# Picks read straight from PSUM, adaLN weights stored by output channel and summed along the row, and the query and key rotation on VectorE, in an eight-core retention and delta-rule block

## The chip, the cores and the metric

The kernel runs on the eight cores of one Trainium2 chip. Each core works alone: it has its own 256 tokens of the output (its "own" tokens) and computes for itself everything that they need of the earlier ones. The time is that of the slowest core, in microseconds of device time, as the median of several runs. Engines are named as in the profile: PE is TensorE (its weight loads are PEld), DVE VectorE, ACT ScalarE, POOL GpSimd, SP the queue that issues most DMAs.

## The reference, cut to what matters

One layer on x (1 x 2048 x 1024). A conditioning vector c gives six rows of 1024 numbers, shift, scale and gate for each half of the layer.

```python
mod = jax.nn.silu(c) @ ada_w[l] + ada_b[l]
shift_a, scale_a, gate_a, shift_m, scale_m, gate_m = jnp.split(mod, N_MOD, axis=-1)
h = modulate(rmsnorm(x, norm_mix_w[l]), shift_a, scale_a)
proj = (h @ w_in[l]).astype(f32)
mixed = token_mix(proj, ...)            # retention heads and gated delta heads, by chunks
x = x + gate_a[:, None, :] * (mixed @ w_out[l])
h = modulate(rmsnorm(x, norm_mlp_w[l]), shift_m, scale_m)
x = x + gate_m[:, None, :] * (jnp.square(jax.nn.relu(h @ w_ff1[l])) @ w_ff2[l])
return rmsnorm(x, norm_final_w)
```

In `token_mix` the retention heads rotate queries and keys (`x1 * cos - x2 * sin`, `x1 * sin + x2 * cos`), and the delta heads solve a unit triangular system for each chunk, `(I + beta * k k^T * decay) sol = rhs`.

## The kernel before, in words

Channels lie on the 128 partitions, tokens on the free axis. 2048 tokens are worked off in four blocks of 512 (`b`), and in each block four heads (`u`): 16 units `n`. The program is software-pipelined over 19 windows `w` of 24 slots `s`: in window `w` the dense projections of unit `w`, the inner products and the triangular inversion of unit `w - 1` (`unit_pe`, `unit_dve`, ...), the second half of the inversion of unit `w - 2` (`whole_...`) and the sequential state chain of unit `w - 3` (`chain_...`, `state_dve`) share the engines. Each engine's program is one list in order of slots; engines meet at semaphores alone, so an instruction that waits holds up everything behind it on its engine. Transfers of one DMA queue land in the order of their issue in this trace.

Dense products (`dense`) take float32 as a high and a low half and three matmuls: lines 547 to 549. A weight tile is loaded into `raw`, ACT copies its high half (line 885), POOL or, late in the program, DVE subtracts it for the low half (lines 1809, 1617).

The start: ACT squares x (line 950), POOL adds the eight squares (line 1880), PE sums over channels (line 582), POOL takes the power, PE spreads 1/rms over a PSUM bank (line 588), POOL multiplies x by it (line 1884). Meanwhile DVE makes silu(c) times the first third of `ada_w`: eight pieces of 128 input channels x 2048 outputs arrive, each is scaled by its partition's silu(c) and added up (lines 1606 and 1610), and PE sums over partitions with 16 products by a column of ones (line 824). From that come scale `A1` and shift `Bm`; ACT (line 960) and DVE (line 1696) modulate x in turns, ACT copies its high half (line 970), POOL and DVE make low halves (lines 1818, 1250). The first window's projection begins behind that.

The other two thirds of `ada_w` follow in 64 pieces of 128x512 (`late`), five in a window at slots 3, 4, 9, 15 and 20 (line 1466); each eight make a group, summed over partitions by four products on PE (line 702) and read by DVE (line 1472).

The inversion, slot 6 of `unit_dve`: `LT` is the product of a PSUM bank `bD` (k k^T) with the decay `Dm` (line 1367). Four picks take the 32x32 blocks of its diagonal, one for each 32 partitions (line 1372), into `Uc`; a reduction and a mask (lines 1375, 1376) make `rows8`, for which PE waits at slot 9 (line 647). POOL makes two level masks from `LT` (line 1847). Slots 10 to 13 invert on DVE in small steps, ending in a transpose (line 1396) that PE needs at slot 15 (line 561). In the state chain PE's lines 690, 693 and 696 alternate with DVE's lines 1443 and 1451 and ACT's 1066.

The last windows: in window 16 POOL rotates the own keys (slots 9 to 11) and the own queries (slots 21 to 23), three products of 128x1024 each (lines 1858 to 1863), while DVE convolves the own queries of the delta heads (`own_conv`, lines 1486 and 1489: one first tap and three further, 128x256).

Of the kernel before, what the change touches and what calls it, by code (L numbers as in the profile page):

```python
# [51 lines left out]
LATE_GROUPS = 4 * D // NT  # L52
LATE = LATE_GROUPS * KT
# [86 lines left out]
ADA_MOVES = (1, 2, 2, 1, 1, 1)  # L140
# [47 lines left out]
LATE_SUM, LATE_COL, LATE_ADD = (3, 4, 9, 15, 20), 3, 5  # L188
# [10 lines left out]
def late_group(w):  # L199

    whole = [sum(late_piece(v, s) is not None for v in range(w) for s in range(SLOTS)) // KT for w in (w - 1, w)]
    return whole[0] if whole[1] > whole[0] else None


LATE_END = max(w for w in range(WALK) if late_group(w) is not None)


# [3 lines left out]
ada0_slot0 ada1_slot1 ada2_slot2 ada3_slot3 ada4_slot4 ada5_slot5 ada_used ada_cols late0 late1 late_sum late_col late_done  # L211
silu_c host_consts wg_split mod_steps mod_ready late_ready
sq_ready sq_added colsum_ready ms_ready rstd_ready diag_ready row_ready row_copied xn_first xn_ready hf_ready hf_odd h_hi h_lo_even h_lo_odd
# [16 lines left out]
def build(nc, w_all, w_gate, ada_first, ada_late, mod_par, par, masks, quad, rmask, xT, xo, rope, rope_own, real, out):  # L230
    ctx = ExitStack()
    with ctx:
# [44 lines left out]
        modp = sb("modp", [P, 88])  # L277
# [50 lines left out]
        mod, adab = small[:, 0:48], modp[:, 8:56]  # L328
        ccol, scol = modp[:, 0:8], small[:, 48:56]
        nrm, gpar = modp[:, 56:80], modp[:, 80:88]  # L330
# [84 lines left out]
        def ada_slot(k):  # L415

            places = (mixA[:, 0:4, :], mixA[:, 4:8, :], mixB[:, 0:4, :], yk4[:, :, :], raw[:, 0:2, :],
                      late[:, :, :])
            return flat(places[k if k < 6 else k - 5])
# [3 lines left out]
        def _(e):  # L423
            e.dma_start(modp[:, :], mod_par).then_inc(S["mod_par_in"], 16)
            e.dma_start(realm, real).then_inc(S["mod_par_in"], 16)
            e.dma_start(xb[:, :, :], xT[0]).then_inc(S["x_in"], 16)
# [25 lines left out]
            for k in range(KT):  # L452
                if k >= 6:
                    e.wait_ge(S["ada_used"], k - 4)
                e.dma_start(ada_slot(k), ada_first[k]).then_inc(ADASEM[k if k < 6 else k - 5], 16)
            e.dma_start(wg[:, :, :], w_gate).then_inc(S["const_in"], 16)

            e.wait_ge(S["ada_used"], 5)
            for g in range(NRAW):
                load(g)  # L460
# [3 lines left out]
            e.wait_ge(S["ada_used"], 6)  # L464
            for i in range(2):
                e.dma_start(late[:, i, :], ada_late[i]).then_inc(LATESEM[i], 16)
            for i in range(2):
                e.dma_start(ropes[:, i, :, :, :], rope[i]).then_inc(ROPESEM[i], 16)
            e.dma_start(ropeT[:, :, :], rope_own).then_inc(S["mask_in"], 16)
            for g in range(NRAW, len(TILES)):  # L470
# [31 lines left out]
        def _(e):  # L502
# [75 lines left out]
            def column_sums(b):  # L578
                e.wait_ge(S["sq_added"], (KT - 1) * (b + 1))
                bC_free("ms_ready", b + 1)  # L580
                for t in range(SUB):
                    m = e.matmul(bC[:, 2 * t:2 * t + 2], sub(sqrow, t), ones[:, 0:2], start=True, stop=True)
                m.then_inc(S["colsum_ready"], 1)
# [114 lines left out]
            def late_columns(g):  # L698
                e.wait_ge(S["late_sum"], KT * (g + 1))
                bC_free("late_done", g + 1)  # L700
                for j in range(SUB):
                    m = e.matmul(bC[:, 2 * j:2 * j + 2], sub(late[:, 2 + g % 2, :], j), ones[:, 0:2], start=True, stop=True)
                m.then_inc(S["late_col"], 1)

            def each(bank, c, lhs, rhs, hs=range(HEADS)):

                for h in hs:
# [1362 lines left out]
```

## Time and profile before

| what | value |
|---|---|
| median of 3 runs | 1072.98 us (1072.84 to 1074.4) |
| the profiled execution | 1073.16 us |
| its span on the slowest core | 1071.3 us (cores: 1065.1 to 1071.3) |
| PE busy | 942.4 us (88%) |
| DVE busy | 727.6 us (68%) |
| ACT busy | 504.0 us (47%) |
| POOL busy | 320.0 us (30%) |

The span runs from the first to the last instruction of the slowest core; busy time is the union of an engine's instructions. Matmuls are pipelined, so a busy PE is not PE at its peak. The granted clock is the share of TensorE's full clock that the chip allowed: 1.00 is 2.4 GHz and 0.50 is 1.2 GHz, and a stretch shows the mean.

### The profile page before, as it was taken

The page shows a single profiled execution, that of the slowest core. Times are in us where ns is not written, and L with a number is a line of the kernel's source. Part 1 is how long each engine was busy: PE and PEld are TensorE (multiplying, and loading weights), DVE is VectorE, ACT ScalarE, POOL GpSimd, SP SyncE. Part 2 cuts the span into 40 slices and gives each one's busy share as a digit, 9 for nine tenths or more (in the row PEclk, how much of TensorE's full clock was granted, in tenths as well). Part 3 has the DMA queues.
Part 4 walks back from the last instruction along what each step waited for, and adds up shares of the span by engine and source line. Part 5 has one row for each costly group of instructions (what it writes and reads, how often), then busy time and mean ns, then how long its engine had stood idle before and what let it go on. Part 6 is the DMA issues. An engine that isn't in the chain of part 4 may idle for free. (4 is left out here: it accounts for less than half of the span.)

```text
span 1071.3 us, 17362 instructions; the slowest of 8 cores (1065.1 to 1071.3 us)
## 1 busy us (share of the span) xinstructions
PE 942.4 (88%) x6052; PEld 834.4 (78%) x6052; DVE 727.6 (68%) x1602; ACT 504.0 (47%) x1259; POOL 320.0 (30%) x239
## 2 busy tenths in 40 slices
PE   0477899899999999999999999996788979999997
PEld 0356678678788788788788888786788879999997
DVE  3667867678759678678578566657675666666664
ACT  2145444663552662643663444463434455555552
POOL 4763333230100120101131111215424434444441
PEclk9998799999999999999999999998999989999999
DMA  8786665545344436434434433211122425555551
GB/s 276 249 254 240 204 189 185 197 131 213 128 133 144 138 129 216 158 112 144 136 129 153 135 103 115 79 60 60 62 78 98 136 92 187 172 180 177 164 189 66
DMA packets 63990, 160.93 MB, mean 150 GB/s; under 512 B 5792, under 2 KB 7072, under 8 KB 62240
## 3 DMA queue, kind: packets, MB, share of 16 engines
q1 hardware_dynamic: 53968, 141.99, 40.1%
q10 hardware_dynamic: 9936, 17.83, 5.4%
q8 instruction: 49, 0.80, 0.3%
q14 instruction: 37, 0.30, 0.1%
HBM read 141.98 MB, written 17.83 MB: 149 GB/s over the span
## 5 line engine op out<-in xcount | busy, mean ns | idle before, releaser
L547 PE MATMUL acc<-hT,w 128*128 128x512 f32 (+2 forms) x960 | 359.0, 374 | 15.2 <-POOL hT L1818 7.9
L549 PE MATMUL acc<-hT,w 128*128 128x512 f32 (+2 forms) x960 | 333.3, 347 | 0.0
L548 PE MATMUL acc<-hT,w 128*128 128x512 f32 (+2 forms) x960 | 333.0, 347 | 0.0
L1809 POOL TENSOR_TENSOR w<-raw,w 128x512 fp32r<-128x512 f32 x120 | 161.7, 1350 | 268.5 <-ACT w L885 268.5
L547 PEld LDWEIGHTS acc<-hT,w 128*128 128x128 f32 x960 | 187.3, 195 | 32.3 <-issue 12.8
L549 PEld LDWEIGHTS acc<-hT,w 128*128 128x128 f32 x960 | 186.1, 194 | 22.9
L548 PEld LDWEIGHTS acc<-hT,w 128*128 128x128 f32 x960 | 187.5, 195 | 13.9 <-issue 0.7
L885 ACT ACTIVATE w<-raw 128x512 fp32r<-128x512 f32 x208 | 128.4, 626 | 47.3 <-PE acc L549 41.4
L1847 POOL TENSOR_TENSOR mixA<-mixA,consts 128x512 f32<-128x512 f32 x32 | 43.7, 1367 | 168.5 <-PE pm L555 89.8
L1321 DVE SCALAR_TENSOR_TENSOR yc<-pg,para,yc 128x512 f32<-128x512 f32 x96 | 79.2, 825 | 0.4
L561 PEld LDWEIGHTS pm<-compact,mixA 128*128 128x128 f32 x512 | 67.4, 196 | 13.8 <-DVE compact L1399 6.3
L547 PE MATMUL acc<-hid,w 128*128 128x256 f32 x256 | 73.8, 288 | 2.7 <-DVE xb L1652 1.8
L1617 DVE TENSOR_TENSOR w<-raw,w 128x512 fp32r<-128x512 f32 x88 | 67.7, 769 | 10.8 <-ACT w L885 10.8
L548 PE MATMUL acc<-hid,w 128*128 128x256 f32 x256 | 72.4, 283 | 0.0
L549 PE MATMUL acc<-hid,w 128*128 128x256 f32 x256 | 72.3, 282 | 0.0
L1451 DVE SCALAR_TENSOR_TENSOR states<-states,eg,pm 128x128 f32<-128x128 f32 x52 | 17.9, 345 | 76.5 <-PE pm L696 76.5
L561 PE MATMUL pm<-compact,mixA 128*128 128x32 f32 x512 | 65.8, 273 | 4.6 <-DVE compact L1396 2.4
L1837 POOL TENSOR_TENSOR small<-small 128x4 f32<-128x4 f32 x16 | 16.1, 1007 | 165.2 <-DVE small L1350 165.2
L1066 ACT ACTIVATE rz<-pm,small 128x128 f32<-128x128 f32 x56 | 21.0, 374 | 89.1 <-PE pm L693 88.7
L555 PE MATMUL pm<-mixA,X 128*128 128x128 f32 x384 | 53.8, 285 | 0.0
L547 PEld LDWEIGHTS acc<-hid,w 128*128 128x128 f32 x256 | 48.9, 191 | 5.2 <-issue 5.2
L555 PEld LDWEIGHTS pm<-mixA,X 128*128 128x128 f32 x384 | 51.0, 198 | 2.5
(259 smaller groups left out, 1700.9 us busy)
## 6 DMA issues: line engine op xcount, KB each, us to landing
raw<-in_w_all SPq DMA_DIRECT2D x104, 512.0 KB, 3.7
w<-w_split SPq DMA_DIRECT2D x96, 512.0 KB, 3.9
w_split<-w SPq DMA_DIRECT2D x32, 512.0 KB, 6.2
late<-in_ada_late ACTq DMA_DIRECT2D x62, 256.0 KB, 3.3
xb<-in_xT SPq DMA_DIRECT2D x4, 2048.0 KB, 10.8
mixA<-in_ada_first SPq DMA_DIRECT2D x3, 1024.0 KB, 14.2
mixB<-in_ada_first SPq DMA_DIRECT2D x2, 1024.0 KB, 15.3
yk<-in_ada_first SPq DMA_DIRECT2D x1, 1024.0 KB, 20.8
```

The source lines that it names most:

```text
L547: e.matmul(bank, whi, x[:, 0, :], start=first, stop=False)
L548: e.matmul(bank, whi, x[:, 1, :], start=False, stop=False)
L549: m = e.matmul(bank, wlo, x[:, 0, :], start=False, stop=last)
L555: m = e.matmul(sub(bank, t), sub(lhs, t), sub(rhs, t), start=True, stop=True)
L561: m = e.matmul(qsub(bank, t), sub(lhs, t), rhs[:, t, :], start=True, stop=True)
L885: e.activation(w2[:, 0, local % HALVES, :], raw[:, tile % NRAW, local % 2 * NT:(local % 2 + 1) * NT], ACT.Copy).then_inc(S["w_hi"], 1)
L1066: e.activation(z_of(n, t), fTR, ACT.Copy, scale=bnk(n)[:, t:t + 1]).then_inc(S["z_ready"], 1)
L1321: ins = e.scalar_tensor_tensor(out=y, in0=pg[:, i, j:j + NT], scalar=cw[:, j:j + 1], in1=y, op0=ALU.mult, op1=ALU.add)
L1451: e.scalar_tensor_tensor(out=s_gdn(n, t + 1) if t + 1 < SUB else s_gdn(n, 0), in0=s_gdn(n, t), scalar=grown(n, 2)[:, t:t + 1], in1=fUpd, o ...
L1617: e.tensor_tensor(w2[:, 1, local % HALVES, :], raw[:, tile % NRAW, local % 2 * NT:(local % 2 + 1) * NT], w2[:, 0, local % HALVES, :].bitca ...
L1809: e.tensor_tensor(w2[:, 1, local % HALVES, :], raw[:, tile % NRAW, local % 2 * NT:(local % 2 + 1) * NT], w2[:, 0, local % HALVES, :].bitca ...
L1847: e.tensor_tensor(by_sub(LM[i]), by_sub(LT), over_subs(level[i]), ALU.mult).then_inc(S["level_mask"], 1)
```

## The change

Three edits that share a file.

1. The picks read `bD` and `Dm` themselves; one further product masks them all at once, and `LT` is made behind the reduction and its mask.
2. `ada_w` is stored transposed, a row for each output channel, and silu(c) stands as a row `crow` on every partition (0.5 * c * (1 + tanh(c/2)), with a tanh of 128x1024 on ACT). One instruction multiplies a 128x1024 piece by `crow` and sums along the row: 16 in the start, in the order scale, shift for each of the eight channel groups, each followed by the one column of `A1` or `Bm` that it gives; 32 later, three in a window. The sums over partitions on PE go. With them changes the order of the start: PE sums the eight squares instead of POOL's adds (64 instructions in place of 8), the products by 1/rms are three on DVE (from PSUM) and five on POOL, ACT alone modulates, group by group, and DVE's low halves stand between its sums. SP issues the row of c ahead of x, and the first weight tile and the gate weights ahead of the `ada_w` pieces.
3. The rotation of window 16 goes from POOL to DVE, at the same slots, and the first `own_conv` from slot 9 to slot 14.

```diff
-LATE_SUM, LATE_COL, LATE_ADD = (3, 4, 9, 15, 20), 3, 5
+LATE_SUM = (3, 9, 20)
...
+            def first_sums():
+                bC_free("ms_ready", 1)
+                for j in range(KT):
+                    e.wait_ge(S["sq_ready"], j + 1)
+                    for t in range(SUB):
+                        m = e.matmul(pm[:, t, 0:2], sub(first_square(j), t), ones[:, 0:2], start=j == 0, stop=j == KT - 1)
                 m.then_inc(S["colsum_ready"], 1)
...
-            for half in range(2):
-                e.wait_ge(S["ada_used"], KT + half)
-                for j in range(8 * half, 8 * half + 8):
-                    m = e.matmul(bF[:, 2 * j:2 * j + 2], sub(ada_slot(0), j), ones[:, 0:2], start=True, stop=True)
-            m.then_inc(S["ada_cols"], 1)
...
-                    if s == LATE_COL and late_group(w) is not None:
-                        late_columns(late_group(w))
...
-                    e.wait_ge(S["level_mask"], 2 * n)
-                    e.tensor_tensor(LT, bD, Dm, ALU.mult).then_inc(S["lt_ready"], 1)
-                    e.wait_ge(S["lt_ready"], n + 1)
 
                     for q in range(QUADS):
                         rows = slice(q * QB, (q + 1) * QB)
-                        m = mark(e.tensor_tensor(Uc[rows], by_quad(LT)[rows, :, q, :],
-                                                 above8[rows].unsqueeze(1).to_broadcast([QB, SUB, QB]), ALU.mult))
+                        m = mark(e.tensor_tensor(Uc[rows], by_quad(bD)[rows, :, q, :], by_quad(Dm)[rows, :, q, :],
+                                                 ALU.mult))
                     after(m)
+                    after(mark(e.tensor_tensor(Uc, Uc, above8.unsqueeze(1).to_broadcast([P, SUB, QB]), ALU.mult)))
...
+                    e.wait_ge(S["level_mask"], 2 * n)
+                    e.tensor_tensor(LT, bD, Dm, ALU.mult).then_inc(S["lt_ready"], 1)
...
+            def ada_sum(i):
+
+                j, shift = divmod(i, 2)
+                at = j if shift else KT + j
+                piece = ada_slot(i)
+                e.wait_ge(ADASEM[i % ADA_RING], 16 * (i // ADA_RING + 1))
+                e.tensor_tensor_reduce(out=piece, in0=piece, in1=crow, scale=0.5, scalar=adab[:, at:at + 1], op0=ALU.mult,
+                                       op1=ALU.add, accum_out=mod[:, at:at + 1]).then_inc(S["ada_used"], 1)
+                e.wait_ge(S["ada_used"], i + 1)
+                if shift:
+                    e.tensor_scalar(Bm[:, :, j], realm, mod[:, j:j + 1], None, ALU.mult).then_inc(S["mod_ready"], 1)
...
+            for i in range(2 * KT):
+                ada_sum(i)
+                if i == 3:
                     mean_squares(0)
+                if i == 5:
                     diagonal(0)
...
+                if i == 8:
+                    e.wait_ge(S["row_copied"], 1)
+                    for j in range(HEAD):
+                        e.tensor_tensor(xb[:, j, :], xb[:, j, :], bC, ALU.mult).then_inc(S["xn_head"], 1)
+                if i in (11, 13, 15):
+                    h_low(0, i - 10)
+                if i == 6:
+                    e.wait_ge(S["wg_split"], 3)
...
+                    if w == UNITS and 9 <= s < 12:
+                        rotate_own(rkown[:, :, :], s - 9, 2, "rk_rot")
+                    if w == UNITS and 21 <= s < 24:
+                        rotate_own(rq, s - 21, 4, "rq_rot")
                     if w == UNITS:
-                        if s == 9:
+                        if s == 14:
                             own_conv(0)
```

How the instructions stand on DVE in slot 6 of window 1, first in the kernel before (`mixA` holds LT and the reduction's mask product, `compact` is Uc, `fold` the small blocks, `quads` constant masks, `mixB` Dm and the rotated keys, `pm` PSUM):

```order
L1367 TENSOR_TENSOR mixA<-pm,mixB 128x512
L1372 TENSOR_TENSOR compact<-mixA,quads 32x128 x4
L1375 TENSOR_REDUCE fold<-compact 128x32
L1376 TENSOR_TENSOR mixA<-fold,quads 128x256
L1379 COPY fold<-quads 128x32
L1232 TENSOR_TENSOR dg<-dg,sqp 128x512
L1411 SCALAR_TENSOR_TENSOR mixB<-pm,ropes 128x4x64
```

And the same place in the changed kernel:

```order
L1370 TENSOR_TENSOR compact<-pm,mixB 32x128 x4
L1373 TENSOR_TENSOR compact<-compact,quads 128x128
L1374 TENSOR_REDUCE fold<-compact 128x32
L1375 TENSOR_TENSOR mixA<-fold,quads 128x256
L1378 COPY fold<-quads 128x32
L1380 TENSOR_TENSOR mixA<-pm,mixB 128x512
L1232 TENSOR_TENSOR dg<-dg,sqp 128x512
L1412 SCALAR_TENSOR_TENSOR mixB<-pm,ropes 128x4x64
```

LT, which was first, is sixth; the picks are first and read PSUM, and one 128x128 product is new.

The second half of DVE's start, behind the diagonal of 1/rms, in the kernel before (`mixA` is the running sum, `small` holds silu(c) and the results):

```order
L1241 TENSOR_TENSOR dg<-consts,small 128x512
L1610 SCALAR_TENSOR_TENSOR mixA<-raw,small,mixA 128x2048
L1610 SCALAR_TENSOR_TENSOR mixA<-late,small,mixA 128x2048
L1610 SCALAR_TENSOR_TENSOR mixA<-mixA,small 128x2048
L1610 SCALAR_TENSOR_TENSOR mixA<-mixB,small,mixA 128x1024 x2
L1684 TENSOR_TENSOR small<-pm,modp 128x16
L1686 TENSOR_TENSOR small<-small 128x64
L1688 SCALAR_TENSOR_TENSOR small<-small,modp 128x8
L1696 TENSOR_SCALAR xb<-xb,small 128x256 x8
L1698 TENSOR_TENSOR wgs<-wg,wgs 128x8x8
L1250 TENSOR_TENSOR hT<-xb,hT 128x512 x4
```

In the changed kernel, from sum 7 to sum 10 (an ISA row of 128x1024 is the product-and-sum, the ISA row of 128x1 behind it reads the sum out):

```order
L1609 ISA mixA,small<-mixA,crow,modp 128x1024
L1609 ISA small 128x1
L1613 TENSOR_SCALAR small<-small 128x8
L1609 ISA mixA,small<-mixA,crow,modp 128x1024
L1609 ISA small 128x1
L1615 SCALAR_TENSOR_TENSOR small<-small,modp 128x1
L1687 TENSOR_TENSOR xb<-xb,pm 128x512 x3
L1609 ISA mixA,small<-mixA,crow,modp 128x1024
L1609 ISA small 128x1
L1613 TENSOR_SCALAR small<-small 128x8
L1609 ISA mixB,small<-mixB,crow,modp 128x1024
L1609 ISA small 128x1
```

What was a run of five long sums and then the modulation is now a row of shorter sums, with the x products and the low halves between them.

Window 16 on DVE, from the rotation of the unit's keys on, before (`yc` is the own convolution, `late` in this place the delta state):

```order
L1417 TENSOR_TENSOR mixB<-mixB 128x512
L1486 TENSOR_SCALAR yc<-pg,para 128x256
L1489 SCALAR_TENSOR_TENSOR yc<-pg,para,yc 128x256 x3
L1385 TENSOR_TENSOR fold<-pm,fold 128x4x7
L1387 TENSOR_TENSOR fold<-fold 128x4x7
L1385 TENSOR_TENSOR fold<-pm,fold 128x4x6
L1387 TENSOR_TENSOR fold<-fold 128x4x6
L1617 TENSOR_TENSOR w<-raw,w 128x512
```

And now, from the first rotation product to the state product of the chain (line 1452, formerly 1451):

```order
L1475 TENSOR_TENSOR rsw<-rsw,ropeT 128x1024
L1386 TENSOR_TENSOR fold<-pm,fold 128x4x7
L1388 TENSOR_TENSOR fold<-fold 128x4x7
L1386 TENSOR_TENSOR fold<-pm,fold 128x4x6
L1388 TENSOR_TENSOR fold<-fold 128x4x6
L1622 TENSOR_TENSOR w<-raw,w 128x512
L1477 TENSOR_TENSOR rkown<-rkown,ropeT 128x1024
L1386 TENSOR_TENSOR fold<-pm,fold 128x4x5
L1388 TENSOR_TENSOR fold<-fold 128x4x5
L1386 TENSOR_TENSOR fold<-pm,fold 128x4x4
L1388 TENSOR_TENSOR fold<-fold 128x4x4
L1452 SCALAR_TENSOR_TENSOR late<-states,eg,pm 128x128
```

The convolution's four taps have left the place ahead of the inversion and the state product, and two of the rotation's three products stand there.

## Rows read from the trace of the kernel before

**Rows 1.** Busy time by stretch: us, five engines' busy us (instructions), granted clock, DMA share, GB/s.

```profile
98.00:710.00 612.00, 581.62 (x3366) 492.18 (x3364) 440.83 (x1135) 305.31 (x846) 111.05 (x88) 0.98 0.45 147
...
110.00:135.00 25.00, 20.37 (x77) 16.77 (x76) 20.85 (x49) 9.60 (x23) 7.70 (x7) 0.73 0.56 192
...
726.00:746.00 20.00, 11.58 (x67) 10.71 (x66) 18.08 (x37) 5.35 (x9) 11.59 (x6) 0.74 0.19 63
```

**Rows 2.** Timeline of the start: start us, busy us, instruction, count, idle before and its releaser.

```profile
12.24 0.63 ACT L950 ACTIVATE dg<-xb 128x512 f32<-128x512 f32 x1 [7.81 <-DMA xb<-in_xT]
...
28.33 1.83 PE L582 MATMUL pm<-consts,dg 128*128 128x2 f32 x8 [28.33 <-POOL dg L1880]
...
37.18 15.58 POOL L1884 TENSOR_TENSOR xb<-xb,th 128x512 f32<-128x512 f32 x8 [3.56 <-ACT th L1094]
...
42.43 4.31 DVE L1610 SCALAR_TENSOR_TENSOR mixA<-mixB,small,mixA 128x1024 f32<-128x1024 f32 x2
...
44.59 6.99 PE L824 MATMUL pm<-consts,mixA 128*128 128x2 f32 x32 [8.12 <-DVE mixA L1610]
...
54.09 1.09 ACT L960 ACTIVATE xb<-xb,small 128x256 f32<-128x256 f32 x2 [5.22 <-DVEq L1691]
...
59.16 0.77 PE L547 MATMUL acc<-hT,w 128*128 128x512 f32 x1 [7.59 <-POOL hT L1818]
...
69.14 0.60 ACT L903 ACTIVATE pg<-acc 128x512 f32<-128x512 f32 x1 [3.94 <-PE acc L549]
```

**Rows 3.** Window 0: a line of its timeline, and PE's wait behind it (total, times, longest).

```profile
78.11 0.75 DVE L1466 SCALAR_TENSOR_TENSOR late<-late,small 128x512 f32<-128x512 f32 x1 [1.86 <-DMA late<-in_ada_late]
...
PE pm L566 <- DVE th L1328: 6.3, 1, 6.3
```

**Rows 4.** PE's waits around the inversion over the whole span, and unit 5's timeline.

```profile
PE pm L647 <- DVE mixA L1376: 13.2, 13, 2.2
...
PE pm L561 <- DVE compact L1396: 2.4, 1, 2.4
...
321.03 0.69 DVE L1367 TENSOR_TENSOR mixA<-pm,mixB 128x512 f32<-128x512 f32 x1
321.75 2.21 DVE L1372 TENSOR_TENSOR compact<-mixA,quads 32x128 f32<-32x128 f32 x4
...
321.79 1.38 POOL L1847 TENSOR_TENSOR mixA<-mixA,consts 128x512 f32<-128x512 f32 x1 [6.18 <-DVE mixA L1367]
...
324.90 0.70 PE L647 MATMUL pm<-mixA,consts 128*128 128x256 f32 x2 [0.47 <-DVE mixA L1376]
```

**Rows 5.** DVE's durations: picks (ns min/median/max), then groups by form (busy us, mean ns).

```profile
L1372 DVE TENSOR_TENSOR compact<-mixA,quads x64: 278/289/1402, 107.6 to 726.1; 32x128 f32<-32x128 f32 x64
...
L1414 DVE TENSOR_TENSOR mixB<-pm,ropes 128x512 f32<-128x512 f32 x16 | 10.9, 680 | 0.0
...
L1328 DVE SCALAR_TENSOR_TENSOR th<-th,yc 128x1024 f32<-128x1024 f32 x1 | 1.2, 1220 | 0.0
...
L1472 DVE TENSOR_TENSOR small<-pm,modp 128x4 f32<-128x4 f32 x8 | 1.3, 159 | 4.0 <-PE pm L702 4.0
```

**Rows 6.** Timeline of PE: one of the eight groups of late column products.

```profile
146.49 0.95 PE L702 MATMUL pm<-consts,late 128*128 128x2 f32 x8
```

**Rows 7.** Timeline of windows 16 and 17: own convolution, rotation of the queries, state chain.

```profile
731.37 2.46 DVE L1486 TENSOR_SCALAR yc<-pg,para 128x256 f32<-128x256 f32 x1
733.86 5.34 DVE L1489 SCALAR_TENSOR_TENSOR yc<-pg,para,yc 128x256 f32<-128x256 f32 x3
...
741.60 0.79 PE L690 MATMUL pm<-late,yk 128*128 128x128 f32 x2 [6.54 <-DVE late L1451]
...
755.39 2.37 POOL L1858 TENSOR_TENSOR rsw<-rsw,ropeT 128x1024 f32<-128x1024 f32 x1 [0.94 <-ACT rsw L1072]
...
766.40 0.80 PE L693 MATMUL pm<-rz,U 128*128 128x128 f32 x2 [5.13 <-DVE rz L1443]
...
786.10 2.46 DVE L1489 SCALAR_TENSOR_TENSOR yc<-pg,para,yc 128x256 f32<-128x256 f32 x3
```

More of the change, by code:

```diff
@@ L51 @@
 E8 = 8
[L52 to L53 removed]
+ADA_RING = 6
+HEAD = 3
+LATE = 4 * D // P
 GSTEPS = 21
@@ L196, in late_piece @@
     return i if i < LATE else None
[L199 to L205, printed above, removed]
+LATE_END = max(w for w in range(WALK) for s in range(SLOTS) if late_piece(w, s) is not None)
 SEMAPHORES = """
@@ L450, in fetch @@
                         SLOTSEM[local % HALVES], 16)
[L452 to L459, printed above, removed]
+            load(0)
+            e.dma_start(wg[:, :, :], w_gate).then_inc(S["wg_in"], 16)
+            for i in range(2 * KT):
+                if i >= ADA_RING:
+                    e.wait_ge(S["ada_used"], i - ADA_RING + 1)
+                e.dma_start(ada_slot(i), ada_first[i]).then_inc(ADASEM[i % ADA_RING], 16)
+            for g in range(1, NRAW):
                 load(g)
@@ L1235, in mean_squares @@
                 e.wait_ge(S["colsum_ready"], b + 1)
-                e.tensor_scalar(ms, bC[:, 0:2 * SUB:2], 1.0 / D, EPS, ALU.mult, ALU.add).then_inc(S["ms_ready"], 1)
+                sums = bC[:, 0:2 * SUB:2] if b else pm[:, 0:SUB, 0:1].rearrange("p t c -> p (t c)")
+                e.tensor_scalar(ms, sums, 1.0 / D, EPS, ALU.mult, ALU.add).then_inc(S["ms_ready"], 1)
             def diagonal(b):
@@ L1668, in _ @@
             e.tensor_scalar(negA, negA, -1.0, None, ALU.mult).then_inc(S["silu_c"], 1)
[L1669 removed]
+            e.scalar_tensor_tensor(out=crow, in0=flat(yc[:, :, :]), scalar=one, in1=crow, op0=ALU.add,
+                                   op1=ALU.mult).then_inc(S["silu_c"], 1)
             e.wait_ge(S["silu_c"], 4)
[L1671 to L1672 removed]
             e.wait_ge(S["mod_par_in"], 32)
[L1674 removed]
@@ L1702, in _ @@
+            h_low(0, KT - 1)
             for w in range(WALK):
                 b, u = divmod(w, HEADS)
-                if u == 0 and b < NB:
-                    for j in range(1 if b == 0 else KT // 2 + 1, KT, 2):
+                if u == 0 and 0 < b < NB:
+                    for j in range(KT // 2 + 1, KT, 2):
                         h_low(b, j)
@@ L1711, in _ @@
                 for s in range(SLOTS):
-                    if s == LATE_ADD and late_group(w) is not None:
-                        late_mod(late_group(w))
+                    if w == 0 and s == 8:
+                        e.wait_ge(S["par_in"], 48)
                     if 3 <= w:
@@ L1893, in _ @@
                         h_low(b, j)
+                if w == 0:
+                    for local in range(2, LEAD):
+                        lo(local)
                 for s in range(SLOTS):
+                    if w == 0 and s == 8:
+                        e.wait_ge(S["par_in"], 48)
                     for d in steps(w, s):
```

203 lines of the change are left out of this document (79 added, 124 removed).

## The prediction, made before the changed kernel was run

> **What bounds the kernel now.** I read the busy time by stretch first, to see which engine fills the middle. Between 98 and 710 us TensorE is busy 581.6 of 612 us, VectorE 440.8 [rows 1]: TensorE's own work bounds this stretch, 30.4 us of idling is on top, and everything taken from its queue there counts in full. Outside it, TensorE starts its first projection matmul only at 59.16, and waits in the tail. So a change can win by an earlier start, fewer TensorE instructions, or fewer of its waits.
>
> Next the granted clock of the same stretches. It is 0.73 in 110 to 135 us and 0.74 in 726 to 746 us, and both hold long waits of TensorE: 2.4 us for unit 0's inversion in the first, 6.54 us for a state product in the second [rows 1, 4, 7]. 25 us x 0.27 = 6.8 us and 20 x 0.26 = 5.2 us are what the lower level takes if all of TensorE's time there scales.
>
> Then the timeline of the start [rows 2]. x lands at 12.24; four column sums are over at 28.33 + 1.83 = 30.2; the products x * 1/rms run on GpSimd from 37.18 to 52.8; the last two conditioning sums on VectorE end at 42.43 + 4.31 = 46.7, 16 column products on TensorE take 6.99 us more, and only then (54.09) does ScalarE modulate the first group of x. TensorE starts at 59.16 and the first tile is evacuated at 69.14. After the first window TensorE waits 6.3 us for VectorE's value half [rows 3].
>
> Last the chain of waits and a window from the middle, for unit 5 [rows 4, 5]: the product LT at 321.03, the four picks, the reduction, and TensorE's product with the block mask at 324.90 after a wait. These waits add up to 13.2 us over 13 units, 2.2 at most. The inversion that follows is waited for once, in unit 0; elsewhere it ends before TensorE needs it.
>
> **The change, part by part.**
>
> *Picks.* A pick takes 0.28 us when free and up to 1.40 [rows 5]: GpSimd's level mask, which LT releases, starts beside them, and the four take 2.21 us in this unit [rows 4]. A product with one operand in PSUM keeps 680 ns for 128x512 in the mean of 16, with GpSimd at work beside some. The new chain is four picks from PSUM (the trace has none from PSUM; the free picks' 0.28 us stand for them, they overlap in part, and 4 x 0.28 bounds them), one more product over as many columns, 0.28 us, then reduction and mask as before. LT's 0.69 and 2.21 us (2.96 from start to start) become about 1.3, so the mask product comes 1.6 us earlier here, and 3 us where several picks collide. LT moves behind it, still on VectorE's path to the inversion, and GpSimd's mask later by some 2.5 us: it has until slot 15, ten us on. So the wait itself, 13.2 us, can go whole; what stays is what TensorE meets next. VectorE's own work up to the end of the inversion shrinks by only about 1 us a unit, and unit 0 has no slack. I keep 5 of the 13.2 us for that: -8 us, bounds 0 and -13.
>
> *Column products dropped.* Eight groups of four products each leave TensorE's queue: one lasts 0.95 us, its last 0.15 or so beside the next matmul [rows 6]. 8 x 0.80 = -6.4 us, on the busy engine, certain to the extent that TensorE bounds there: bounds -4 and -7.6 (0.95 each).
>
> *Late sums.* 64 products of 128x512 become 32 product-and-sums of 128x1024. The trace has no such instruction. The nearest row is the 128x1024 product-and-add with both sources in SBUF, 1.22 us [rows 5]; two of 128x1024 beside GpSimd took 4.31 us, 2.15 each [rows 2]. I take 1.22 plus a read-out of the sum like a small 128x4 instruction, 0.16 us [rows 5]: 1.38 us against two of 0.75 [rows 3], so VectorE's total stays. But the block at slot 9 stands directly in front of the inversion, 0.63 us longer than before: at most 11 windows x 0.63 = +7 us, at least 0; I take +2. One wait goes: in window 0 VectorE stood 1.86 us for the third piece's DMA behind the 2 MB of x [rows 3]; at slot 9 it now needs the second, loaded long before.
>
> *The start.* c as a row (0.5 MB) now goes ahead of x: at x's rate (2 MB by 12.24) x lands some 2 us later. GpSimd's seven adds go, but TensorE sums all eight squares: 64 instructions at 1.83/8 = 0.23 us, 14.6 us from about 14.9, so 29.5 instead of 30.2. The chain through power, diagonal and row is then where it was, and the row is copied at 37 to 38. By then VectorE has done seven of 16 sums: it stood for the column sums behind sum 3 and for ScalarE's three small copies behind sum 6, and all later sums are queued behind both waits. Left are nine sums, three products of x from PSUM and four low halves, these seven at 0.68 each = 4.8 us [rows 5]. A sum with read-out and one small follow-up is 1.22 + 0.33 = 1.55 us alone, 2.15 + 0.33 = 2.5 beside GpSimd, which has five products and the even low halves. So the last sum ends between 38 + 4.8 - 0.7 + 14 = 56 and 64.6; I take 60. Then group 7: two modulations and a copy on ScalarE, 1.09 + 0.63 us (as long as the square) [rows 2], a low half of 0.68, and its three matmuls, 1.3 us: first tile done at 63.7, where before its evacuation began at 69.14. The other groups are consumed as they come: the first is multiplied behind sum 8, near 38 + 2 x 2.5 + 0.7 = 44, and with 1.7 us on ScalarE and a low half on GpSimd behind its five products TensorE starts near 48 instead of 59.16. It is at the slow pace when the first tile ends, which costs about 1 us more than before: 5.4 - 1, -4 us. GpSimd's weight halves for the second tile come after ScalarE's third and fourth copy, 1.5 us behind; that cover is thin. At the end of the window TensorE waits for VectorE anyway (6.3 us), and VectorE gains the 1.86 us wait and one product of 0.75: in all window 1 begins 6.5 us earlier, bounds 0 and -12.
>
> *Rotation.* GpSimd rotates keys and then queries, three products each, the first of the queries' 2.37 us [rows 7]. Beside the keys' set VectorE's own convolution takes 2.46 + 5.34 = 7.8 us; three of its four taps take 2.46 us when free, so 3.3 bounds the four. The state product stands behind it, and TensorE waits 6.54 us for that, then 5.13 us in the next window behind the second set. On VectorE a 128x1024 product is 1.22 us [rows 5]. Two of them stand ahead of the state product in the first case, and the convolution moves behind the inversion: 7.8 - 2.4 = 5.4 us earlier. In the second case three products (3.7 us, from the swap's end at 755.3) a weight half (0.7, like another 128x512 product) and a free convolution (3.3) end near 763, where TensorE goes on at 766.4: 3 us. Together -8 us, bounds -3 and -11.
>
> *Clock.* Where the waits shrink, I let half of the 12 us above come back, less a little as the waits don't vanish: -5, bounds 0 and -10.
>
> The sum is made against the profiled execution's 1073.16 us (span 1071.3, 1.9 around it; the median of the runs is 0.2 lower): 1073.2 - 8 - 6.4 + 2 - 6.5 - 8 - 5 = 1041.3, so **1041 us**.
>
> The Trainium skill has a rule against the sums: its Vector Engine (DVE) Microarchitecture Reference, § 7, says that a two-source instruction of the scalar-tensor-tensor shape with both sources in SBUF and not bf16 runs at half throughput. The 128x1024 row of 1.22 us is such an instruction; against 0.75 for 128x512 it shows 0.92 ns for each further column and no halving, but no row here shows one that also accumulates. By the row the sum is 1041 us, by the rule the second rival's 1055.
>
> **The rivals.**
>
> *The waits only move.* TensorE comes earlier to slot 15, the state products and the clock's low stretches stay. For it: unit 0 is waited for there already, and VectorE's chain is hardly shorter. Against: no other unit is. Without the terms for picks and clock: 1041 + 13 = 1054 us. Chance 0.2.
>
> *The product-and-sum runs at half rate.* Twice 0.92 ns for each of 1024 columns and the 0.28 us that is left over make 2.16 us instead of 1.22. At the start nine sums on the path add 0.94 each, +8.5 us; in the windows the 11 blocks in front of the inversion add 10, half of it absorbed: 1041 + 14 = 1055 us. The rule named above is this case. Chance 0.12.
>
> *Slower.* The same half rate with VectorE nowhere able to absorb it: all 32 late sums hold up TensorE through VectorE's in-order queue, +30 us, and at the start GpSimd's products alternate with the sums, +14: 1041 + 44 = 1085 us. It decides from about 0.7 us extra on the path for each of the 48 sums, since the other terms give 32. VectorE is idle 28% of the middle, which speaks against it. Chance 0.03.
>
> *The start gives nothing.* Sums at 2.5 us to the end and the weight halves late: 1047.5 us. Chance 0.1, inside the main case's range.
>
> **How the numbers follow.** The main case has 0.65 with the last rival counted in it, 1033 to 1049. The range reaches over the first two rivals: 1031 to 1058. A measurement of this kernel can tell about 0.2%, 2 us, from no change; all cases but the slower one lie far below: faster 0.95, same 0.02, slower 0.03.
>
> **What would show it.** Picks: the four under 1 us together, no level mask beside them, and TensorE's waits for the mask product near nothing; else the chain was not this. Start: TensorE's first projection matmul near 48, first evacuation near 64, window 1 beginning 6 us earlier. Sums: 1.2 to 1.4 us alone, about 2.2 beside GpSimd. Rotation: the waits of 6.5 and 5.1 us below 3. Clock: the two stretches above 0.85. The prediction is wrong if the sums take over 1.9 us alone, if waits for the inversion in slot 15 grow to 10 us, or if the first tile ends after 67.

## The result, and the profile after

The changed kernel takes 1059.63 us (median of 4 runs, 1055.73 to 1060.39) beside 1073.33 for the kernel before in the same session: a ratio of 0.9864, 95% interval 0.9838 to 0.9889. That is faster by 1.4%, where 3% were forecast: about 14 us of 32, and outside the range. In the later sessions some cores, mostly a pair, often ran at a lower granted clock for a stretch after about 760 us, so the times below are medians of the runs that were free of it, with their number behind them; the conditioning kernel, which had no such run, is compared by its other cores, and such cores are left out of the last column of the table below. For the kernel before, which ran in every session, that median is 1073.65 (12 runs, 1072.75 to 1075.14); the changed kernel ran in the first session alone.

The head of the page, of the profiled execution (1060.39 us):

```profile
span 1058.6 us, 17190 instructions; the slowest of 8 cores (1049.4 to 1058.6 us)
...
PE 943.4 (89%) x6012; PEld 833.7 (79%) x6012; DVE 714.5 (67%) x1645; ACT 507.4 (48%) x1267; POOL 286.1 (27%) x223
```

TensorE is as busy as before (942.4 us), so busy time does not tell what changed. The next view is where the lead over the kernel before grew and shrank: the start of every projection matmul of line 547 in both traces, median over the eight cores, after minus before (us):

```
                     1st matmul  window 1  its 3rd tile  window 4  window 8  window 10  window 16  feed-forward
changed                 -9.6       -3.1        +0.3        +1.4      +0.7      +2.0       -4.8       -14.0
picks alone             +0.1       -0.4        -0.8        +0.7      -0.8      +0.1       -3.2        -1.5
rotation alone          +0.2        0.0        -0.2        -0.5      -0.8      -0.8       -0.9        -8.9
conditioning alone     -10.1       -3.5        -0.7        +1.1      +2.5      +4.4       +0.9        +1.8
late sums moved         -9.8       -3.4        -0.6        -0.2      -4.0      -5.4      -10.7       -20.1
that, and x later      -10.1       -3.2        -4.9        -3.9      -7.5      -9.0      -14.8       -22.0
```

(Each row is one profiled execution; the lower rows are the experiments.) In the first row the start's 9.6 us are down to 3.1 when window 1 begins and gone two weight tiles later; up to window 10 another 1.7 us are lost, from there to window 16 6.8 are won, and 9.2 in the tail.

The timeline of the start, which answers to [rows 2]:

```profile
15.05 2.19 ACT L941 ACTIVATE yk<-xb 128x512 f32<-128x512 f32 x4 [6.55 <-DMA xb<-in_xT]
...
15.82 6.96 PE L590 MATMUL pm<-consts,yk 128*128 128x2 f32 x32 [15.82 <-ACT yk L941]
...
36.98 8.10 POOL L1866 TENSOR_TENSOR xb<-xb,th 128x512 f32<-128x512 f32 x5 [3.46 <-ACT th L1095]
...
41.60 2.36 DVE L1609 CUSTOM_DVE_ANT_0 mixA<-mixA,crow,modp 128x1024 f32<-128x1024 f32 x1
...
49.35 0.76 PE L547 MATMUL acc<-hT,w 128*128 128x512 f32 x1 [13.09 <-POOL hT L1816]
...
57.91 1.28 DVE L1609 CUSTOM_DVE_ANT_0 mixA<-mixA,crow,modp 128x1024 f32<-128x1024 f32 x1
...
59.31 2.38 DVE L1609 CUSTOM_DVE_ANT_0 mixA<-mixA,crow,modp 128x1024 f32<-128x1024 f32 x1
...
65.75 0.50 PE L547 MATMUL acc<-hT,w 128*128 128x512 f32 x1 [0.19 <-POOL w L1807]
...
67.25 0.60 ACT L897 ACTIVATE pg<-acc 128x512 f32<-128x512 f32 x1 [1.36 <-DVE small L1461]
```

The steps are the predicted ones, each one to two us late: first matmul 49.35 (48 forecast), last sum over at 61.7 (60), second tile begun at 65.75 (first tile done 63.7). Then comes what was not forecast. Windows at the end of window 0 (PE, PEld, DVE, ACT, POOL busy us, granted clock, DMA share, GB/s), after:

```profile
84.00:98.00 14.00, 4.03 (x20) 3.12 (x18) 5.32 (x17) 3.78 (x11) 1.48 (x2) 0.77 1.01 290
98.00:110.00 12.00, 10.35 (x36) 8.94 (x37) 5.99 (x12) 7.63 (x21) 4.62 (x4) 0.55 1.00 336
98.00:710.00 612.00, 582.49 (x3343) 493.15 (x3344) 430.81 (x1148) 308.98 (x857) 116.89 (x91) 0.97 0.46 150
110.00:135.00 25.00, 21.07 (x99) 17.62 (x97) 22.29 (x50) 11.80 (x29) 9.36 (x7) 0.86 0.64 217
726.00:746.00 20.00, 16.29 (x137) 15.75 (x136) 16.06 (x38) 7.84 (x16) 5.00 (x4) 1.00 0.24 80
```

and before:

```profile
84.00:98.00 14.00, 7.68 (x37) 6.27 (x36) 10.99 (x31) 6.23 (x15) 3.57 (x3) 0.84 0.64 229
98.00:110.00 12.00, 12.00 (x62) 10.18 (x61) 7.26 (x13) 10.01 (x27) 5.28 (x5) 0.90 0.67 209
```

In 84 to 98 us every engine of the changed kernel works less than half of the time, and only the DMA engines are full. TensorE's clock on this core falls behind that (0.55, so mostly 1.2 GHz, where before it had 0.90), which is why the better 0.86 in 110 to 135 [rows 1] is no gain here: the low stretch lies earlier. (On the other seven cores 98 to 110 us have 0.66 to 0.87, and 0.64 to 0.87 before.) What stands is read from the timeline of 94 to 100 us, after:

```profile
94.22 0.63 ACT L879 ACTIVATE w<-raw 128x512 fp32r<-128x512 f32 x1 [12.12 <-DMA w_split<-w]
...
98.26 1.34 DVE L1329 SCALAR_TENSOR_TENSOR th<-th,yc 128x512 f32<-128x512 f32 x1 [8.70 <-ACT th L988]
...
99.65 0.69 PE L566 MATMUL pm<-consts,th 128*128 128x128 f32 x2 [11.63 <-DVE th L1329]
```

ScalarE's next copy of a weight half needs a place that is free once the half in it has been written out to memory; it waits 12.12 us for that, and a tanh behind it in its queue, a VectorE product and TensorE wait in turn. TensorE's 6.3 us [rows 3] became 11.6 (over the eight cores 7.0 to 11.6, before 4.4 to 6.9). From 89.6 to 94.2 us no engine of this core computes. The write-out that ScalarE waits for was issued at 73.06 us and landed at 94.12. Why the write-out is late is seen on SyncE's queue (total, times, longest) and in the transfers of 60 to 110 us (number, KB, median us to landing):

```profile
SPq L458 <- DVE small L1609: 34.6, 10, 10.0
```

```profile
w_split<-w SPq DMA_DIRECT2D x14, 512.0 KB, 10.7
...
xb<-in_xT SPq DMA_DIRECT2D x1, 2048.0 KB, 18.9
```

where the kernel before had

```profile
w_split<-w SPq DMA_DIRECT2D x11, 512.0 KB, 7.3
...
xb<-in_xT SPq DMA_DIRECT2D x1, 2048.0 KB, 11.4
```

The ring of six half-megabyte places makes SyncE wait ten times for a sum, and ten loads that wait for nothing stand behind these waits: they land at 55.7 to 65.3 us where before they had landed by 51.8. So in window 0 the DMA engines are still full when the next block's 2 MB of x is issued, and the write-outs stand behind it. The Trainium skill, HBM Reference, "Specifications (TRN2)", gives a core about 358 GB/s when both cores of a pair stream. The traces are near that: 290 and 336 GB/s here at a DMA share of 1.0, and 361 in a kernel below.

In the middle, the waits of TensorE from 60 to 700 us, after (total, times, longest), which answer to [rows 4]:

```profile
PE pm L698 <- DVE states L1452: 8.5, 5, 2.5
PE pm L561 <- DVE compact L1397: 7.3, 2, 3.9
...
PE pm L655 <- DVE mixA L1375: 0.6, 2, 0.4
```

and unit 5's picks with the mask product:

```profile
321.72 1.24 DVE L1370 TENSOR_TENSOR compact<-pm,mixB 32x128 f32<-32x128 f32 x4
322.99 0.29 DVE L1373 TENSOR_TENSOR compact<-compact,quads 128x128 f32<-128x128 f32 x1
```

The picks do what the change says: 1.24 us for four instead of 2.21 (not quite the "under 1 us together" that was to tell), and the wait for the mask product falls from 13.2 to 0.6 us over the whole span. But slot 15 goes from 2.4 to 7.3. In unit 4 the states are waited for longer. Its rows after, and before:

```profile
285.89 1.28 DVE L1461 CUSTOM_DVE_ANT_0 late<-late,crow,modp 128x1024 f32<-128x1024 f32 x1
287.10 0.08 DVE L1461 DVE_READ_ACCUMULATOR2_ANT small<- 128x1 f32 x1
...
291.93 0.49 PE L698 MATMUL pm<-states,yk 128*128 128x128 f32 x2 [2.53 <-DVE states L1452]
```

```profile
285.90 0.74 DVE L1466 SCALAR_TENSOR_TENSOR late<-late,small 128x512 f32<-128x512 f32 x1
...
291.27 0.68 PE L690 MATMUL pm<-states,yk 128*128 128x128 f32 x2 [1.85 <-DVE states L1451]
```

VectorE comes to slot 9 at the same time in both. The late sum there is 0.62 us longer, read-out included (1.36 to 0.74), and TensorE's wait 0.68; in unit 8 it grows by as much, from 1.85 to 2.53 us again. What the granted clock does behind it is shown with the late-slots experiment.

The tail, after, which answers to [rows 7]:

```profile
728.95 1.21 DVE L1477 TENSOR_TENSOR rkown<-rkown,ropeT 128x1024 f32<-128x1024 f32 x1
...
731.19 0.49 PE L698 MATMUL pm<-late,yk 128*128 128x128 f32 x2 [3.02 <-DVE late L1452]
...
735.24 2.42 DVE L1491 SCALAR_TENSOR_TENSOR yc<-pg,para,yc 128x256 f32<-128x256 f32 x3
...
752.48 0.49 PE L701 MATMUL pm<-rz,U 128*128 128x128 f32 x2 [2.22 <-DVE rz L1444]
```

The waits of 6.54 and 5.13 us are now 3.02 and 2.22, and three taps of the convolution take 2.42 us instead of 5.34.

### The profile page after: what moved, and what is told of

The parts are those of the page before. It is cut to its first block and busy times, and to the rows that moved or that the text cites. A ratio compares the mean times of both kernels' runs of the same rounds, so it can differ in the third digit from the quotient of the medians.

```text
span 1058.6 us, 17190 instructions; the slowest of 8 cores (1049.4 to 1058.6 us)
## 1 busy us (share of the span) xinstructions
PE 943.4 (89%) x6012; PEld 833.7 (79%) x6012; DVE 714.5 (67%) x1645; ACT 507.4 (48%) x1267; POOL 286.1 (27%) x223
## 5 line engine op out<-in xcount | busy, mean ns | idle before, releaser
L547 PE MATMUL acc<-hT,w 128*128 128x512 f32 (+2 forms) x960 | 360.1, 375 | 25.6 <-POOL hT L1816 13.2
L993 ACT ACTIVATE mixA<-pm 32x128 f32<-32x128 f32 x64 | 17.2, 269 | 75.2 <-PE pm L561 74.6
## 6 DMA issues: line engine op xcount, KB each, us to landing
late<-in_ada_late SPq DMA_DIRECT2D x2, 512.0 KB, 10.1
```

The lines of the kernel that those rows point to most:

```text
L547: e.matmul(bank, whi, x[:, 0, :], start=first, stop=False)
```

## The experiments

**Each part by itself.** Three kernels: before with the picks alone, before with the rotation alone, and the changed kernel with both undone.

> The kernel before with the picks part alone. Theory 'early units move, late units gain': in units 0 to 2 the 2 us waits at the mask product come back as waits at slot 15 and at state products, since VectorE's chain to the inversion is no shorter; the half-microsecond waits of the ten other units go: -3 to -5 us, 1068 to 1070. Rival 'the waits vanish' (the prediction's own term): -8 or more, 1065 or less. Rival 'all waits only move': 1072 to 1074.

> The kernel before with the rotation part alone. In the profile of the changed kernel TensorE's lead grows by 7.7 us between the starts of windows 16 and 18. Theory 'the rotation gives what the prediction said, clock included little': -7 to -9 us, 1064 to 1066. Rival 'it needs the picks beside it': -3 us or less, 1070 or more.

> The changed kernel with picks and rotation undone, so that only the conditioning part is left. Theory 'the start is lost to transfers': first projection matmul near 49, but window 1 no earlier than before, and TensorE waits some 11 us for the value half behind ScalarE's wait for the write-out of a split weight; the columns that are gone pay against longer late sums: 0 to -3 us, 1070 to 1073. Rival 'conditioning gives its -11 and the parts are in each other's way': 1062 to 1065.

Picks alone: 1072.16 us (6 runs), -1.5. Up to window 10 nothing, then 3.3 us of lead by window 16, as the first theory has it; but half of that is given back where GpSimd still rotates. Core 0's waits in 684 to 790 us there:

```profile
PE pm L690 <- DVE late L1451: 10.3, 2, 8.7
```

The state product that waited 6.5 us on this core of the kernel before waits 8.7: TensorE comes earlier to a chain that is not earlier. So in the whole time the rival "all waits only move" is nearer than -3 to -5.

Rotation alone: 1065.87 us (3 runs), -7.8, as expected, with no need of the other parts.

Conditioning alone: the mean span of 40 core records is 1068.6 us beside 1068.3 (110 records) before, and the ratio on record is 1.0028 (0.9996 to 1.0060): no gain. By its landmarks 10.1 us are won at the first matmul and 0.7 are left in window 1, and from there to window 10 it loses 5.1 us, although the column products are gone. Nothing of the -11 for it is there.

The three add up to about -9, the change has -14. The table shows where: picks and conditioning lose 1.7 and 0.9 us of lead between window 16 and the feed-forward when GpSimd rotates; with the rotation on VectorE the tail gives 8.0 by itself and 9.2 beside them. That is 3.8 of the 5 us.

**The transfers of window 0.** Two edits, apart:

```diff
             for i in range(2 * KT):
...
                 e.dma_start(ada_slot(i), ada_first[i]).then_inc(ADASEM[i % ADA_RING], 16)
-            for g in range(1, NRAW):
-                load(g)
...
+                if i == 11:
+                    for g in range(1, NRAW):
+                        load(g)
...
-                if g % (4 * HEADS) == 4 and b + 1 < NB:
+                if g % (4 * HEADS) == 6 and b + 1 < NB:
```

> The changed kernel with ten loads (two weight tiles, masks, parameters, two late pieces, rope) moved in SyncE's queue from behind the 16th first-conditioning load to behind the 12th, so that they stand behind fewer waits for a free place of the ring. Theory 'transfers': they land by about 45 us instead of 65, the write-outs of window 0 no longer queue, ScalarE's 12.1 us wait falls below 5, window 1 starts 5 to 8 us earlier and the 17 us at the lower clock shrink: 1050 to 1055. Rival 'VectorE and GpSimd': the low halves and the late sums of window 0 hold TensorE up whatever the transfers do: 1058 to 1062. Rival '2 MB of x': the next block's load alone blocks the write-outs: 1057 to 1061, wait still near 12.

> The changed kernel with the 2 MB load of the second block of x moved in SyncE's queue from behind weight tile 4 to behind weight tile 6, so that the write-outs of split weights 4 to 7 stand ahead of it. The moved loads of the run before gave only about 2 us, and ScalarE's wait for a write-out stayed near 10 us. Theory 'x stands in front of the write-out': the write-out that took 21 us from issue to landing lands some 7 us (2 MB at 290 GB/s) earlier, ScalarE's 12.1 us wait falls below 5, TensorE's 11.6 us wait below 5, window 1 starts 5 to 8 us earlier: 1051 to 1055. Rival 'all bytes have to pass anyway': x then comes too late for window 1's squares, the wait moves there: 1057 to 1061.

Early loads: 1057.52 us (5 runs), 2.1 under the changed kernel and in the range of the rival that names x; the changed kernel's own four runs spread over more than that (1055.73 to 1060.39). The loads landed at 39.6 to 48.2 us, yet x still took 18 us to land and ScalarE still waited 9.9. Their place was a small part of the cause: the first theory, as sized, falls.

x later: 1061.13 us (5 runs), no gain in the time. But the theory's place was right. TensorE's wait is

```profile
PE pm L566 <- DVE th L1329: 4.4, 1, 4.4
```

instead of 11.6 (4.3 to 5.4 over the cores), and the third tile of window 1 comes at -5.1 instead of +0.3. The lead is lost later, at the third and fourth block (-3.8 in window 4, +0.6 in window 6; -0.6 in window 8, +4.2 in window 10): the edit moved x there too, and TensorE's waits for ScalarE's `rz` grew from 4.7 to 15.1 us. What the rival says of x coming too late holds for those blocks, not for the second.

```diff
+                if i in (12, 15):
+                    g = 3 + i // 15
+                    load(g)
+                    save(g - NRAW)
...
-            e.wait_ge(S["ada_used"], 2 * KT)
...
+                        if b == 0 and j < 4:
+                            lo(2 + j // 2)
```

> The changed kernel with the ten loads moved as in the early-loads run, and with weight tiles 3 and 4, the first four write-outs and the halves of weight tile 1 before the end of the first conditioning sums, so that 3 MB more pass while the transfers are idle (52 to 62 us in the early-loads run). Theory 'window 0 is a stage of transfers that starts too late': its transfers end 8 to 10 us earlier, TensorE's wait at the end of window 0 falls below 4: 1049 to 1053. Rival 'the order behind x': the write-out that is waited for still stands behind x: 1055 to 1058.

Early write-outs: 1056.23 us (5 runs), not 1049 to 1053 but in the range of the rival. The rival's mechanism did not hold, though: TensorE's wait falls to 4.4 us too, but window 1 now begins 0.9 us earlier than before instead of 3.1. The likely reason is the weight halves that were moved forward on ScalarE and GpSimd, ahead of the first tiles' work; that was not tried apart.

**The late sums.** No late sum at slot 9 in the windows whose VectorE also has the next block's squares or products:

```diff
-LATE_SUM = (3, 9, 20)
+LATE_SUM = [(3, 20) if w % 4 in (1, 2) else (3, 9, 20) for w in range(WALK)]
```

> The changed kernel with no late sum at slot 9 in windows 1, 2 (and 5, 6, 9, 10), where VectorE also adds the next block's squares or multiplies it; the last sums move to windows 11 and 12. Theory 'the 0.6 us by which the product-and-sum is longer stands in front of the inversion and the state step': TensorE's waits of 3.9 and 3.3 us at slot 15 of units 0 and 1 and of 2.53 us for the states of units 4 and 8 each fall by 0.7 to 1.3 us, and low-clock spells of 3.4 us with them: 4 to 8 us, 1052 to 1056. Rival 'VectorE catches up elsewhere': less than 1.5 us, 1058 to 1060.

1053.14 us (5 runs), 6.5 under the changed kernel; the rival falls. In the table the loss up to window 10 turns into 4.8 us of gain. Clock and waits agree. The stretch of unit 8, 445 to 465 us, in the kernel before, in the changed one and in this one:

```profile
445.00:465.00 20.00, 17.11 (x102) 14.22 (x102) 18.56 (x50) 7.91 (x20) 2.57 (x2) 1.00 0.37 122
```

```profile
445.00:465.00 20.00, 16.80 (x91) 14.22 (x90) 17.37 (x47) 6.36 (x16) 2.94 (x2) 0.91 0.36 121
```

```profile
445.00:465.00 20.00, 18.57 (x123) 16.34 (x122) 16.15 (x41) 7.73 (x21) 3.01 (x2) 1.00 0.32 107
```

All eight cores show these values: 1.00, 0.91 and 1.00. Unit 4's stretch, 280 to 300 us, shows 0.91 on all cores of the changed kernel and 1.00 on all of this one, but the kernel before had 0.91 on two of its cores already (one is the core whose rows stand above) and 1.00 on six. And the waits at slot 15 and for the states of this kernel:

```profile
PE pm L698 <- DVE states L1452: 7.5, 6, 1.5
...
PE pm L561 <- DVE compact L1397: 5.5, 2, 2.9
```

> The changed kernel with the three edits of these runs together. If start and middle are apart from each other, their gains add: 1042 to 1049. If the middle's waits only take over what the start gives, it is no better than the best single one: 1050 to 1053.

All together: 1060.32 us (5 runs). The sum missed, and its landmarks say why: it holds both x in every block (-1.4 in window 4, +1.1 in window 6) and the slower first tiles.

```diff
-                if g % (4 * HEADS) == 4 and b + 1 < NB:
+                if g % (4 * HEADS) == (4 if b else 6) and b + 1 < NB:
```

> The late-slots kernel (1053.1 us in its undisturbed runs) with the load of x moved behind weight tile 6 for the second block alone. In the run with x moved in every block window 1 began 5.4 us earlier than in the changed kernel, and the lead was lost near 284 and 470 us, where the third and fourth block's x comes. Theory 'start and middle are apart': the 5 us add to the late slots' 6.5: 1046 to 1049. Rival 'the lead of window 1 is taken up by the next wait for VectorE': 1051 to 1054.

> The kernel of the run before it with the ten loads moved as in the early-loads run (2 us there). Theory 'window 0 is a stage of transfers': with x out of the way the 2 us that the loads brought come on top or less of it: 1044 to 1048. Rival 'one wait, two cures': no gain over the run before it, within 1 us.

With x later for the second block alone, on top of the late slots: 1047.53 us (3 runs), 12 us under the changed kernel, 26 under the kernel before, and, with the next one, the best of all. Start and middle add. Core 0, end of window 0:

```profile
84.00:98.00 14.00, 9.53 (x44) 7.86 (x43) 9.92 (x22) 7.70 (x21) 5.00 (x4) 0.88 1.03 303
98.00:110.00 12.00, 10.81 (x57) 8.84 (x56) 8.46 (x18) 9.21 (x23) 5.75 (x5) 1.00 1.05 361
```

The DMA engines are as full as in the changed kernel, but in another order, and TensorE works 9.53 us in 84 to 98 us, where the changed kernel's eight cores have 4.0 to 7.0. The ten loads bring nothing on top (1047.57, 2 runs): one wait, two cures.

**What picks and columns are worth.**

> The late-slots kernel with the picks undone. Theory 'VectorE's chain to the inversion is the limit in the units where it also carries squares, products and late sums; elsewhere the picks pay': picks are worth 4 to 6 us here (1.6 alone, 5.7 up to the start of window 16 beside the conditioning part): 1057 to 1059. Rival 'they are worth the prediction's 8': 1061 or more. Rival 'as alone': 1054 to 1056.

```diff
-                for j in range(SUB):
-                    m = e.matmul(bC[:, 2 * j:2 * j + 2], sub(late[:, 2 + g % 2, :], j), ...)
+                m = e.matmul(bC[:, 0:2], sub(late[:, 2 + g % 2, :], 0), ...)
```

> The kernel before with three of the four column products of each of the eight late groups left out (the late conditioning columns are then wrong), so 24 fewer small products on TensorE and nothing else. Theory 'TensorE bounds the middle, each product off its queue counts': three quarters of the prediction's 6.4 us, 4 to 5.5 us, 1068 to 1069.5. Rival 'VectorE's waits give the beat': TensorE only comes earlier to its waits, less than 2 us, 1071.5 or more.

Late slots without picks: 1056.47 us (3 runs), so the picks bring 3.3 there, 5.1 of lead by window 16; between the theory's 4 to 6 and "as alone", and less than half of 8. The mask product's wait is back:

```profile
PE pm L655 <- DVE mixA L1377: 9.2, 12, 1.5
```

Columns: this is the kernel before without three of the four products of each late group. 1072.57 us (5 runs), -1.1, and 2.5 us of lead at window 16. The rival is right in the time: three quarters of the columns give a quarter of what they were to give. The price of a product was right: the time from a group's start to the next matmul falls from 0.81 to 0.14 us, which takes 5.4 us off the queue in eight groups. But the rival's cause is not seen: the listed waits of core 0 in the middle add up to 26.6 us in both kernels. The granted clock of that core in 160 to 210 us is 0.97 here and 1.00 in the kernel before, which is some 1.5 us as an estimate (50 us x 0.03).

## Why the prediction was wrong

By the table, the start was to give 6.5 us and has given nothing at window 1's third tile; picks, columns and late sums were to give 12.4 together and give 5.1 from there to window 16; rotation and clock were to give 13, and the tail gives 9.2.

**The start failed.** "At the end of the window TensorE waits for VectorE anyway ... in all window 1 begins 6.5 us earlier." The first steps came within about 2 us of the forecast, and 3.1 us reached window 1. There VectorE was not the end of the wait: it stood for ScalarE, ScalarE for a write-out, and that for its turn behind 2 MB of x. The prediction followed each engine's queue through the start but not SyncE's: with TensorE ahead, window 0 asks for the same megabytes in less time, and the loads begin later. Moving x past two tiles brings 4 to 5 us back by window 1's third tile, and 5.6 in the time when it is done for the second block alone; that is shown. The ring's waits, the first theory after the result, are worth about 2 us alone and nothing with x moved.

**The late sums were mis-sized.** Price and place were right: 1.36 us with read-out (1.38 forecast), in front of the inversion, 0.62 longer each. What failed is "at most 11 windows x 0.63 = +7 us, at least 0; I take +2". The conditioning kernel loses 5.1 us from window 1's third tile to window 10, although the columns, worth about one by there, are gone; so the term is some +6 as an estimate, near its upper bound. In units 4 and 8 the wait grows by all of the excess, and in unit 8 the clock's low stretch behind it comes on top. Taking six of the eleven sums out of slot 9 gives 6.5 us, where six times the excess is 3.7 and six whole sums are 8.2: it takes away more than the excess, as the kernel before had a sum at that place too.

**The columns were mis-sized.** -6.4 was "certain to the extent that TensorE bounds there". Three quarters of them bring 1.1 us; scaled, 1.5, and 3.3 by window 16. This was tried on the kernel before, not beside the other parts. A span that is 95% busy does not say that every product off the queue counts: 5.4 us came off, and 2.5 of lead were left.

**The picks were mis-sized.** The wait named went whole (13.2 to 0.6). Of the 8 us, 1.5 came alone and 3.3 once the late sums were out of the way. In units 0 and 1 the 2.1 us waits stand at slot 15 again (3.9 and 3.3 us; before 2.4 in unit 0, and in unit 1 none there but 1.2 at the next step of an inversion); what TensorE meets next is the end of VectorE's chain to the inversion. That is the rival "the waits only move", for the units where it matters most; the 5 us kept for it were too few.

**The rotation was right.** -8 forecast, -7.8 alone, 9.2 of lead in the tail of the changed kernel; the waits are 3.0 and 2.2, around the 3 that was to tell. The two waits shrink by 6.4 us together; the 7.8 and 9.2 hold whatever the clock gave back there as well, which the prediction booked apart.

**The clock** came back in the tail (726 to 746 us: 1.00, and 0.83 to 1.00 over the cores, where before it was 0.74 to 0.83). For the inversion of unit 0 the prediction read one core: 110 to 135 us had 0.73 on core 1, but 0.86 to 0.93 on the other seven, and it has 0.86 to 0.93 now on all eight. So the sign "above 0.85" came true and nothing was won by it.

**The rival of half rate** did not come. By the rule of the Trainium skill, Vector Engine (DVE) Microarchitecture Reference, § 7, and the prediction's rows the product-and-sum would take 2.16 us; the trace does not agree, with 1.26 to 1.30 us in 42 of 48. The trace names the instruction a custom one, not the scalar-tensor-tensor shape of that rule, so an accumulating instruction of that shape is still untried.

What stays open: why the picks and conditioning kernels lose 1.7 and 0.9 us in the tail is read from one wait and the clock's rows, and was not tried by itself; nor is it settled where the rest of the 5.4 us goes that the columns took off TensorE's queue.

## What to carry to other kernels

When an edit lets an engine start a stage earlier, list the bytes that the stage must move and who stands behind them in the issuing queue: a large load ahead of a small write-out is a wait for every engine that reuses the buffer. A longer instruction costs at least its whole excess in the windows where its engine is the one that is waited for, so choose its place window by window. Read the clock's stretches on all cores before pricing one of them. Price a removed wait by the next wait on the same engine, not by its own length.

## What the hardware showed that was not expected

The product-and-sum of 128x1024 takes 1.26 to 1.30 us with a read-out of 0.08, little more than the plain product-and-add (1.22 us); the six long ones (1.87 to 2.38 us) all ran beside a GpSimd instruction. Its small follow-ups of 0.16 to 0.23 us took 1.1 us seven times in the start. Two of them, each with the GpSimd instruction that was running when it began:

```profile
19.91 1.68 POOL L1807 TENSOR_TENSOR w<-raw,w 128x512 fp32r<-128x512 f32 x1 [19.47 <-ACT w L879]
...
20.51 1.10 DVE L1615 SCALAR_TENSOR_TENSOR small<-small,modp 128x1 f32<-128x1 f32 x1
...
47.55 1.65 POOL L1816 TENSOR_TENSOR hT<-xb,hT 128x512 fp32r<-128x512 f32 x1 [2.48 <-ACT hT L968]
...
48.12 1.12 DVE L1613 TENSOR_SCALAR small<-small 128x8 f32<-128x8 f32 x1
```

VectorE's instruction ends 0.02 us (21.61) and 0.04 us (49.24) after GpSimd's (21.59 and 49.20): it stands until the other is over, and its own size does not matter. The Trainium skill, SBUF — State Buffer, "SBUF: two separate sides", describes such a lock: VectorE, in an instruction with two SBUF inputs or in a two-port mode, and GpSimd share a pair of ports, and whichever starts first keeps it for its whole instruction. The trace agrees at these places, and the other five of the seven end within 0.04 us of a GpSimd instruction too; only the small powers of 128x4 were seen running beside a sum without holding it.

The 64 picks that read PSUM take 0.27 to 0.30 us each, where those that read SBUF took up to 1.40 [rows 5]; only three of them ran beside a GpSimd instruction, as the level mask now comes behind them.

A little more waiting can cost more than itself. In unit 8 TensorE's wait for the states was 1.85 us before, and the granted clock of 445 to 465 us stayed at 1.00 on all eight cores; it is 2.53 us after the change, and the clock is 0.91 on all eight. In 20 us that is some 1.8 us as an estimate, on top of 0.68. Length alone does not decide it: in unit 4 the same 1.85 us were followed by 0.91 on two cores of the kernel before and by 1.00 on six.
